# Modulation rows by way of DRAM in a two-layer hybrid block: loads instead of diagonal matmuls, squares and weight splits moved

## The chip, the cores and the metric

The kernel runs on one core of one Trainium2 chip. The metric is the device time of one execution in microseconds (us), lower is better. Five engines work side by side and are joined by semaphores alone: TensorE (PE), VectorE (DVE), ScalarE (ACT), GpSimd (POOL) and SyncE (SP, which issues the loads and stores).

## The reference, cut to what matters

Two layers; each computes from a conditioning vector six rows of 1,024 numbers for each of two streams (512 latent tokens, 256 context tokens). These rows shift, scale and gate the tokens:

```python
mod_lat = (cond_lat @ w_mod[l] + b_mod[l])[:, None, :]
sh1, sc1, gt1, sh2, sc2, gt2 = jnp.split(mod_lat, 6, axis=-1)
...
x = x + gt1 * _merge(...)                               # m @ w_out at its end
...
h2 = _rmsnorm(x, g_norm2[l]) * (1.0 + sc2) + sh2        # ctx likewise, in the first layer
...
f = _peer(tok, ...)                                     # 16 experts of each of 8 heads per token
x = x + gt2 * f
```

`_rmsnorm` divides a token by the root of the mean of its squares. The change touches how `gt1`, `sc2`, `sh2` and `gt2` come to stand in all 128 partitions, where the squares of the second norm are summed, and which engine prepares two of the eight blocks of `w_out`.

## The kernel before, in words

Tokens lie in tiles of 128, one token a partition, 1,024 features along it: `c.xs` holds six tiles (`NT`, four latent and two context). The kernel is a list of phases (`build`, L2651). Between two phases all engines meet at a barrier, so the times of the phases add up; inside one, each engine runs its own instruction list in order.

Matrix products run in three passes of halves: each fp32 operand is cut by ScalarE into a rounded high part (L297, L2397) and by VectorE or GpSimd into the rest, the low part (`split`, L263). `SplitRing` (L271) does so for weight blocks of 128x1024: `load` issues the loads on SP, `round_ahead` rounds on ScalarE, `split` subtracts on GpSimd; `prepare` (L319) does both on GpSimd (L294 is the rounding, L263 the rest).

- `phase_mod` (L750, first layer) and `phase_mod_beside` (L892, second layer, with a share of the first layer's expert gathers beside it) multiply the conditioning by `w_mod` and end in `c.mod`, the modulation values with the features on the partitions: 128 x 48 columns x 2 streams (L882, L1005). Two more VectorE instructions form (1 + scale) x gain in `c.ab` (L887, L1010).
- `Rows` (L2242) turns such a column into a row in every partition. Per 128 features, VectorE multiplies the identity by the column (L2258), TensorE multiplies ones by that diagonal (L2268); four diagonals are in turn, and after eight of them ScalarE copies 1,024 columns from PSUM (L2275).
- `phase_out` (L2370) makes the rows `gt1` with `Rows` (two in layer 0, one in layer 1), cuts the merged activations into halves (ScalarE L2397, VectorE L263), rounds eight blocks of `w_out` (ScalarE L297), splits them (GpSimd L263), and multiplies (L2415). The first 24 matmuls (first tile, half of the columns) wait for four split blocks, the next for all eight (L2410). VectorE scales by `gt1` (L2432) and adds to `c.xs` (L2435).
- `phase_norm2` (L2442) squares the tiles on ScalarE with a running sum (`act_norm`, L1019), makes six rows in layer 0 and three in layer 1 with `Rows` (L2258, L2268, L2275), then the mean on VectorE (L1037), the root on ScalarE (L1029), its reciprocal (L1039), and only then goes through the tiles: VectorE multiplies (L2491) and adds (L2494), TensorE transposes (L2507), ScalarE rounds (L2476), VectorE splits from PSUM (L263). GpSimd prepares four blocks of `wq` meanwhile.
- `phase_experts` and the `..._beside` phases gather the experts: one indirect load per expert slot and token tile (L466), dotted by VectorE (L637) and summed by TensorE (L518).

The order inside each engine is written out by hand.

Of the kernel before, what the change touches and what calls it, by code (L numbers as in the profile page):

```python
# [19 lines left out]
F32 = mybir.dt.float32  # L20
# [146 lines left out]
class Chip:  # L167

    def __init__(self, nc, ctx, io):  # L170
# [12 lines left out]
        self.ab = sb("ab", [P, 2, KD, 2])  # L183
        self.stat = sb("stat", [P, 2, 16])
        self.psum = ctx.enter_context(nc.psum_tensor("psum", [P, 8 * 512], F32))
        self.xs = self.at(0, NT, D)
# [84 lines left out]
class SplitRing:  # L271
# [38 lines left out]
    def split(self, eng, engine=None, blocks=None):  # L310

        nc = self.c.nc
        for n in range(self.ahead, len(self.blocks)) if blocks is None else blocks:
            s, kt = n % self.slots, self.blocks[n][1]
            eng.wait_ge(self.high_ready, n - self.ahead + 1)
            split(nc, engine or nc.gpsimd, self.high[:, s, 0:kt], self.low[:, s, 0:kt],
                  self.raw[:, s, 0:kt]).then_inc(self.ready, 1)
# [432 lines left out]
def phase_mod(c, layer, lay):  # L750
# [14 lines left out]
    rows = c.at(178, 2, 512)  # L765
# [3 lines left out]
    with Phase(nc) as ph:  # L769
# [9 lines left out]

        @ph.block.sync  # L780
        def _(sp):
            sp.dma_start(c.cols[:], io["cols"][layer]).then_inc(cols_in, 16)
            mlp.sync(sp)
            for n in range(2 * chunks):
# [3 lines left out]
                if n >= RAW and x_loads:  # L788
                    sp.dma_start(*x_loads.pop(0)).then_inc(x_in, 16)

        @ph.block.scalar
        def _(act):
# [26 lines left out]
            keep(chunks - 1)  # L819

# [7 lines left out]
        def _(pe):  # L828
# [25 lines left out]
            turn(chunks - 1)  # L854

        @ph.block.vector
        def _(dve):
# [28 lines left out]
            for n, (sc, g) in enumerate(((SC1, C_G1), (SC2, C_G2))):  # L886
                st.do(nc.vector.scalar_tensor_tensor(  # L887
                    out=c.ab[:, n], in0=c.mod[:, sc:sc + KD], scalar=1.0,
                    in1=c.cols[:, g:g + KD].unsqueeze(2).to_broadcast([P, KD, 2]), op0=ALU.add, op1=ALU.mult))

def phase_mod_beside(c, layer, lay, share, moves):  # L892
# [9 lines left out]
    rows, sel = c.at(189, 2, 512), c.at(184, 2)  # L902
    TURNED = 3 * 512
    with Phase(nc, gathers=True) as ph:
# [5 lines left out]
        moved = ph.sem("moved")  # L910

        @ph.block.sync
        def _(sp):
# [8 lines left out]
            sp.wait_ge(moved, 16 * len(moves))  # L922

        @ph.block.scalar
        def _(act):
# [14 lines left out]
            keep(n_all // 2 - 1)  # L940

# [13 lines left out]
        def _(pe):  # L955
# [31 lines left out]
            turn(n_all // 2 - 1)  # L987

        @ph.block.vector
        def _(dve):  # L990
# [18 lines left out]
            for n, (sc, g) in enumerate(((SC1, C_G1), (SC2, C_G2))):  # L1009
                st.do(nc.vector.scalar_tensor_tensor(  # L1010
                    out=c.ab[:, n], in0=c.mod[:, sc:sc + KD], scalar=1.0,
                    in1=c.cols[:, g:g + KD].unsqueeze(2).to_broadcast([P, KD, 2]), op0=ALU.add, op1=ALU.mult))
# [6 lines left out]
def act_norm(c, act, tiles, sq, ms, root, between=None):  # L1019
# [6 lines left out]
    if between is not None:  # L1026
        between(act)
# [4 lines left out]
def dve_norm(c, dve, st, tiles, sq, ms, root):  # L1032
# [3 lines left out]
    dve.wait_ge(sq, n)  # L1036
# [10 lines left out]
def phase_norm1(c, layer):  # L1047
# [8 lines left out]
    with Phase(nc) as ph:  # L1056
# [21 lines left out]
        def _(dve):  # L1078
# [5 lines left out]
            for j, (k, s) in enumerate(jobs):  # L1084
                dve.wait_ge(turned, j + 1)
                nc.vector.tensor_scalar(c.hT[:, k, span[s]], c.bank(j % 8, (L_LAT, L_CTX)[s]), c.ab[:, 0, k, s:s + 1],
# [17 lines left out]
def phase_norm1_apart(c, tiles, s, into, xn, junk, ring_of, by_vector, share, moves=()):  # L1104
# [6 lines left out]
    with Phase(nc, gathers=share.experts is not None) as ph:  # L1111
# [39 lines left out]
        def _(dve):  # L1151
# [9 lines left out]
            for k in range(KD):  # L1161
                share.vector(dve, k + 1)
                dve.wait_ge(turned, k + 1)
                nc.vector.tensor_scalar(value_at[:, k], c.bank(k % 4, n_tiles * P), c.ab[:, 0, k, s:s + 1],
# [1077 lines left out]
class Rows:  # L2242

    def __init__(self, c, ph, wanted):

        self.c, self.wanted, self.n_all = c, wanted, len(wanted) * KD  # L2250
        self.diag = c.at(197, 4, P)
        self.made, self.spread, self.kept = (ph.sem(s) for s in ("diagonals_made", "rows_spread", "rows_kept"))

    def vector(self, dve):
        for n in range(self.n_all):
            if n >= 4:
                dve.wait_ge(self.spread, n - 3)
            self.c.nc.vector.tensor_scalar(self.diag[:, n % 4], self.c.ident[:], self.wanted[n // KD][0](n % KD), None,  # L2258
                                           ALU.mult).then_inc(self.made, 1)

    def tensor(self, pe):
        for n in range(self.n_all):
            w = n // KD
            pe.wait_ge(self.made, n + 1)
            if n % KD == 0 and w >= 4:
                pe.wait_ge(self.kept, w - 3)
            at = (w % 4) * 1024 + (n % KD) * P
            self.c.nc.tensor.matmul(self.c.psum[:, at:at + P], self.c.ones[:], self.diag[:, n % 4], start=True,  # L2268
# [484 lines left out]
```

## Time and profile before

| | us |
|---|---|
| median of three runs | 5551.96 (5547.89 to 5558.19) |
| profiled execution | 5560.93 |
| its span, first to last instruction | 5559.0 |
| TensorE / VectorE / ScalarE / GpSimd busy | 3805.2 / 3349.7 / 2002.9 / 2014.7 |
| mean granted TensorE clock | 0.82 of full speed |

The profile is one execution, taken by the hardware profiler. A row of its timeline gives the start in us from the span's start, the duration in us (of several merged instructions together, with their count behind an x), the engine, the line of the kernel, the operation, what it writes and reads, and in brackets how long the engine had been idle and what released it. SPq is the instruction queue of SyncE. A busy share over the whole span mixes phases with very different limits; here the rows of single phases are read.

### The profile page before, as it was taken

To read this page: it belongs to the slowest core of one execution; us is meant where nothing else is said; L and a number is where in the kernel's file an instruction comes from. 1 tells how busy PE (TensorE), PEld (TensorE's weight loads), DVE (VectorE), ACT (ScalarE), POOL (GpSimd) and SP (SyncE) were. 2 spreads that over 40 slices of the span, in tenths; PEclk is the share of its full clock that TensorE was granted. 3 is DMA by queue.
4 is the path that set the end of the run, shared out by engine and by line. 5 is a ranking of instruction groups with operands and counts; after the bars stand their busy time and mean duration, and the time that the engine had idled before them with its cause. 6 is when DMAs were issued, how large, how long until landed. Compare 5 with 4: busy or idle time off the path is not lost. (4 is left out here: it accounts for less than half of the span.)

```text
span 5559.0 us, 59850 instructions
## 1 busy us (share of the span) xinstructions
PE 3805.2 (68%) x19548; PEld 1872.1 (34%) x19548; DVE 3349.7 (60%) x7118; ACT 2002.9 (36%) x5166; POOL 2014.7 (36%) x1537
## 2 busy tenths in 40 slices
PE   6899879977555555555567767688976555555554
PEld 3686348866111111111122234356853111111111
DVE  6623451232777777777677777654134777777776
ACT  5422012222343343434344344405223434343343
POOL 4121002221444444444474345401423444444443
PEclk8999989988777777777778889889978777776777
DMA  5011001111999999999998989811216999999998
GB/s 232 16 50 61 4 27 63 63 46 38 421 419 411 416 412 417 416 415 413 368 360 357 361 340 358 322 50 37 98 52 247 419 410 420 410 414 415 412 416 344
DMA packets 228372, 1521.85 MB, mean 274 GB/s; under 512 B 25876, under 2 KB 26260, under 8 KB 56028
## 3 DMA queue, kind: packets, MB, share of 16 engines
q0 software_dynamic: 184320, 1342.26, 59.1%
q1 hardware_dynamic: 43740, 175.77, 8.5%
q8 instruction: 154, 2.52, 0.2%
q14 instruction: 158, 1.29, 0.1%
HBM read 1506.92 MB, written 11.01 MB: 273 GB/s over the span
## 5 line engine op out<-in xcount | busy, mean ns | idle before, releaser
L518 PE MATMUL psum<-arena 64*64 64x512 f32 x10240 | 1769.7, 825 | 1288.6 <-ACT arena L497 1286.2
L466 POOL DMA_INDIRECT arena<-in_uv,arena x1280 | 1455.5, 1137 | 1756.6 <-PE psum L518 1373.2
L637 DVE SCALAR_TENSOR_TENSOR arena<-arena 128x1024 f32<-128x1024 f32 x1280 | 1628.4, 1272 | 747.7 <-DMA arena<-in_uv,arena 720.5
L518 PEld LDWEIGHTS psum<-arena 64*64 64x64 f32 x10240 | 418.0, 169 | 2583.2 <-ACT arena L497 1988.7
L1503 PE MATMUL psum<-view_at,view_at 128*128 128x512 f32 (+1 forms) x4896 | 968.0, 359 | 22.3 <-PEq L164 12.6
L263 POOL TENSOR_TENSOR view_at<-view_at,view_at 128x1024 fp32r<-128x1024 f32 (+1 forms) x196 | 455.0, 2331 | 1407.2 <-ACT view_at L297 1364.7
L486 ACT ACTIVATE arena<-arena 128x1 f32<-128x1 f32 x1280 | 258.2, 202 | 1864.9 <-DVE arena L637 1860.1
L1503 PEld LDWEIGHTS psum<-view_at,view_at 128*128 128x128 f32 x4896 | 814.6, 191 | 195.9 <-issue 65.6
L497 ACT ACTIVATE arena<-arena 128x64 f32<-128x64 f32 x1280 | 445.1, 348 | 55.2 <-PE psum L518 13.3
L490 ACT ACTIVATE arena<-arena 128x1 f32<-128x1 f32 x1280 | 376.8, 294 | 46.7 <-ACT arena L486 0.4
L297 ACT ACTIVATE view_at<-view_at 128x1024 fp32r<-128x1024 f32 (+1 forms) x176 | 163.3, 938 | 322.4 <-DMA view_at<-in_w_in 182.3
L2364 DVE TENSOR_TENSOR view_at<-view_at,psum 128x768 f32<-128x768 f32 (+1 forms) x48 | 39.4, 821 | 376.6 <-PE psum L1503 376.6
L263 DVE TENSOR_TENSOR view_at<-view_at,view_at 128x2048 fp32r<-128x2048 f32 (+5 forms) x102 | 170.6, 1696 | 85.2 <-ACT view_at L2330 36.1
L2415 PE MATMUL psum<-view_at,view_at 128*128 128x512 f32 x480 | 115.5, 404 | 32.4 <-POOL view_at L263 18.8
L2199 ACT ACTIVATE arena<-psum 128x256 f32<-128x256 f32 (+2 forms) x17 | 7.2, 421 | 300.6 <-PE psum L2188 300.0
L975 PE MATMUL psum<-view_at,cond 128*4 128x512 f32 x192 | 61.9, 445 | 75.8 <-ACT view_at L934 50.2
L2415 PEld LDWEIGHTS psum<-view_at,view_at 128*128 128x128 f32 x480 | 93.8, 196 | 53.7 <-issue 29.6
L486 ACT ACT_TABLE_LOAD x85 | 109.1, 1283 | 1.5
L1223 PE MATMUL psum<-view_at,view_at 128*128 128x256 f32 (+1 forms) x528 | 93.8, 339 | 17.4 <-PEq L164 17.4
L637 DVE DVE_READ_ACCUMULATOR arena<-arena 128x1 f32 x1280 | 104.9, 82 | 0.0
L477 ACT ACT_TABLE_LOAD x80 | 102.6, 1283 | 2.7 <-PEq L164 1.3
L540 DVE MAX8 arena<-arena 128x8 f32<-128x128 f32 (+1 forms) x240 | 81.5, 340 | 35.5 <-DVE arena L538 1.0
(239 smaller groups left out, 3617.9 us busy)
## 6 DMA issues: line engine op xcount, KB each, us to landing
view_at<-in_w_in SPq DMA_DIRECT2D x108, 512.0 KB, 5.9
view_at<-in_w_mod SPq DMA_DIRECT2D x48, 1024.0 KB, 9.6
arena<-in_uv,arena POOLq DMA_INDIRECT x1280, 11.7
view_at<-in_w_br SPq DMA_DIRECT2D x48, 256.0 KB, 2.6
view_at<-in_w_out SPq DMA_DIRECT2D x16, 512.0 KB, 7.9
view_at<-in_wq SPq DMA_DIRECT2D x16, 512.0 KB, 5.1
keep_spectrum<-arena SPq DMA_DIRECT2D x18, 256.0 KB, 7.5
arena<-in_dft SPq DMA_DIRECT2D x1, 4096.0 KB
```

What stands on the lines that cost most here:

```text
L263: return eng.tensor_tensor(lo, x, hi.bitcast(F32), ALU.subtract)
L297: self._high(act, lambda out, x: self.c.nc.scalar.activation(out, x, ACT.Copy), n)
L466: nc.gpsimd.indirect_dma_start(out=self.slots[i % self.ring], out_offset=None, in_=self.table, in_offset=bass.IndirectOffsetOnAxis(ap=self ...
L477: nc.scalar.activation(self.exps[:, u % 2], self.topc, ACT.Exp, bias=self.small[:, u % 2, 0:1], accum_out=self.small[:, u % 2, 1:2]).then_ ...
L486: nc.scalar.activation(self.gelus[:, q, k:k + 1], self.dots[:, q, k:k + 1], ACT.Gelu).then_inc(self.act_steps, 1)
L490: nc.scalar.activation(self.scaled[:, q, k:k + 1], self.gelus[:, q, k:k + 1], ACT.Copy, scale=self.probs[:, q, k:k + 1]).then_inc(self.act ...
L497: nc.scalar.activation(self.diag[:, i % 4], self.ident2, ACT.Copy, scale=self.scaled[:, q, k:k + 1]).then_inc(self.diag_ready, 1)
L518: last = nc.tensor.matmul(self.c.psum[tokens, at:at + 512], self.diag[rows, k % 4], self.slots[k % self.ring][rows, D + h * 512:D + (h + 1 ...
L637: nc.vector.scalar_tensor_tensor(out=self.junk, in0=self.slots[i % self.ring][:, 0:D], scalar=1.0, in1=self.h2_turned if i % 2 else self.h ...
L1223: last = nc.tensor.matmul(out, h[:, k, at], m[:, lo:hi, k, :], start=(k == 0 and i == 0), stop=(k == KD - 1 and i == 2))
L1503: last = nc.tensor.matmul(c.psum[:, at + lo:at + hi], a[:, k], b[:, k, lo:hi], start=(k == 0 and i == 0), stop=(k == kt - 1 and i == 2))
L2415: last = nc.tensor.matmul(c.bank(2 * (t % 4) + h), a[:, k, t * P:(t + 1) * P], b[:, 4 * h:4 * h + 4, k, :], start=(k == 0 and i == 0), sto ...
```

## The change

1. At the end of both modulation phases, (1 + scale) x gain of the second norm overwrites its scale in `c.mod`. TensorE transposes `c.mod` for each stream, ScalarE copies 48 x 256 from PSUM, and SP stores the two streams (48 x 128 each) in a DRAM tensor and waits for the stores.
2. `Rows` goes. Each row is loaded from DRAM into all 128 partitions (`spread_row`): `gt1` and the rows of the second norm in `phase_out`, behind the loads of `w_out` on SP's queue; `gt2` in `phase_norm2`, behind the loads of `wq`.
3. `phase_out` squares each tile on ScalarE after its addition; `phase_norm2` starts with the mean.
4. VectorE splits blocks 2 and 3 of `w_out` (counted from 0), after the halves of the activations; GpSimd splits the other six. TensorE's first 24 matmuls wait for two blocks of GpSimd and two of VectorE, the next for all.

The diff, cut to its core:

```diff
 # phase_mod and phase_mod_beside
+        def keep_rows(sp):
+            sp.wait_ge(rows_made, 1)
+            for s in range(2):
+                sp.dma_start(c.mod_rows[layer][s], turned_rows[0:N_MOD, s]).then_inc(rows_stored, 16)
+            sp.wait_ge(rows_stored, 32)
...
             keep(chunks - 1)
+            act.wait_ge(mod_turned, 2)
+            nc.scalar.activation(turned_rows[0:N_MOD], c.psum[0:N_MOD, 0:2 * P].rearrange("p (s q) -> p s q", s=2),
+                                 ACT.Copy).then_inc(rows_made, 1)
...
             turn(chunks - 1)
+            pe.wait_ge(mod_ready, 2)
+            for s in range(2):
+                nc.tensor.transpose(c.psum[0:N_MOD, s * P:(s + 1) * P], c.mod[:, :, s], c.ident[:]).then_inc(mod_turned, 1)
...
+                nc.vector.scalar_tensor_tensor(
+                    out=c.mod[:, sc:sc + KD] if n else c.ab[:], in0=c.mod[:, sc:sc + KD], scalar=1.0,
...
+def spread_row(c, layer, base, s):
+    row = c.mod_rows[layer][s:s + 1, base:base + KD].rearrange("a k q -> a (k q)")
+    return row.to_broadcast([P, D])
...
 # phase_out
-        gt1 = Rows(...)
             ring.load(sp, None)
+            for s in range(streams):
+                sp.dma_start(rows[s], spread_row(c, layer, GT1, s)).then_inc(gate_in[s], 16)
+            for s in range(streams):
+                sp.dma_start(rows_a[s], spread_row(c, layer, SC2, s)).then_inc(norm_in, 16)
+                sp.dma_start(rows_b[s], spread_row(c, layer, SH2, s)).then_inc(norm_in, 16)
+            sp.wait_ge(norm_in, 32 * streams)
...
-            ring.split(pool)
+            ring.split(pool, blocks=(0, 1, 4, 5, 6, 7))
...
-                if k == 3:
-                    gt1.scalar(act)
             ring.round_ahead(act, -1, proj)
+            for t in range(nt):
+                act.wait_ge(steps, t + 1)
+                if t >= 2:
+                    act.wait_ge(sq, t - 1)
+                nc.scalar.activation(junk[:, t % 2], c.xs[:, t], ACT.Square, accum_out=c.stat[:, 0, t:t + 1]).then_inc(sq, 1)
...
-                        pe.wait_ge(ring.ready, 4 * h + 4)
+                        pe.wait_ge(ring.ready, 6 if h else 2)
+                        pe.wait_ge(w_by_vector, 2)
...
-            dve.wait_ge(gt1.kept, len(gt1.wanted))
+            ring.split(dve, nc.vector, (2, 3), w_by_vector)
             for t in range(nt):
+                if t in (0, NT_LAT):
+                    dve.wait_ge(gate_in[t // NT_LAT], 16)
...
 # phase_norm2
-        mod_rows = Rows(c, ph, wanted)
             ring.load(sp, None)
+            for s in range(2 if full else 1):
+                sp.dma_start(c.at(128 + 4 * s, D), spread_row(c, layer, GT2, s)).then_inc(gate_in, 16)
+            sp.wait_ge(gate_in, 32 if full else 16)
...
-            act_norm(c, act, tiles, sq, ms, root, between=mod_rows.scalar)
+            act.wait_ge(ms, 1)
+            nc.scalar.activation(c.stat[:, 1, 0:len(tiles)], c.stat[:, 1, 0:len(tiles)], ACT.Sqrt).then_inc(root, 1)
...
-            mod_rows.vector(dve)
-            dve_norm(c, dve, st, tiles, sq, ms, root)
-            dve.wait_ge(mod_rows.kept, len(wanted))
+            dve_norm(c, dve, st, tiles, None, ms, root)
```

## Rows read from the trace of the kernel before

**Rows 1.** Costliest groups: line, engine, operation, count, busy us, mean ns, idle before

```profile
L637 DVE SCALAR_TENSOR_TENSOR arena<-arena 128x1024 f32<-128x1024 f32 x1280 | 1628.4, 1272 | 747.7 <-DMA arena<-in_uv,arena 720.5
```

**Rows 2.** Timeline of the second norm's phase, layer 0

```profile
1223.95 0.87 DVE L2258 TENSOR_SCALAR arena<-ident,ab 128x128 f32<-128x128 f32 x4 [0.78 <-PEq L164]
...
1226.84 14.85 DVE L2258 TENSOR_SCALAR arena<-ident,mod 128x128 f32<-128x128 f32 x16
...
1227.12 1.04 POOL L294 CAST view_at<-view_at 128x1024 fp32r<-128x1024 f32 x1 [68.28 <-DMA view_at<-in_wq]
...
1228.23 2.41 POOL L263 TENSOR_TENSOR view_at<-view_at,view_at 128x1024 fp32r<-128x1024 f32 x1
...
1252.24 1.28 DVE L2491 SCALAR_TENSOR_TENSOR arena<-arena,stat 128x1024 f32<-128x1024 f32 x1
1253.56 1.23 DVE L2494 TENSOR_TENSOR arena<-arena 128x1024 f32<-128x1024 f32 x1
...
1254.93 1.94 PE L2507 MATMUL psum<-ident,arena 128*128 128x128 f32 x8 [5.53 <-DVE arena L2494]
...
1261.56 1.22 DVE L263 TENSOR_TENSOR view_at<-psum,view_at 128x1024 fp32r<-128x1024 f32 x1
```

**Rows 3.** The same phase in layer 1

```profile
4116.65 0.87 DVE L2258 TENSOR_SCALAR arena<-ident,ab 128x128 f32<-128x128 f32 x4 [0.78 <-PEq L164]
...
4138.74 1.28 DVE L2491 SCALAR_TENSOR_TENSOR arena<-arena,stat 128x1024 f32<-128x1024 f32 x1
```

**Rows 4.** Timeline of the last kernel phase, the final norm

```profile
5547.54 1.04 ACT L1025 ACTIVATE arena<-arena 128x1024 f32<-128x1024 f32 x1
...
5548.69 1.28 ACT L1029 ACT_TABLE_LOAD   x1
...
5550.43 4.87 DVE L2609 SCALAR_TENSOR_TENSOR arena<-arena,stat 128x1024 f32<-128x1024 f32 x4
```

**Rows 5.** Timeline of the output phase, layer 0

```profile
1129.80 3.04 ACT L2397 ACTIVATE view_at<-view_at 128x768 fp32r<-128x768 f32 x4 [5.89 <-PEq L164]
...
1133.36 7.03 DVE L263 TENSOR_TENSOR view_at<-view_at,view_at 128x768 fp32r<-128x768 f32 x8
...
1137.90 7.67 ACT L297 ACTIVATE view_at<-view_at 128x1024 fp32r<-128x1024 f32 x8
1139.02 19.81 POOL L263 TENSOR_TENSOR view_at<-view_at,view_at 128x1024 fp32r<-128x1024 f32 x8 [32.22 <-ACT view_at L297]
...
1149.62 7.10 PE L2415 MATMUL psum<-view_at,view_at 128*128 128x512 f32 x24 [15.61 <-POOL view_at L263]
...
1158.89 61.76 PE L2415 MATMUL psum<-view_at,view_at 128*128 128x512 f32 x264 [2.17 <-POOL view_at L263]
```

**Rows 6.** The same phase in layer 1

```profile
4049.02 2.19 ACT L2397 ACTIVATE view_at<-view_at 128x512 fp32r<-128x512 f32 x4 [4.11 <-PEq L164]
...
4056.31 18.61 POOL L263 TENSOR_TENSOR view_at<-view_at,view_at 128x1024 fp32r<-128x1024 f32 x8 [20.38 <-ACT view_at L297]
...
4065.69 8.23 PE L2415 MATMUL psum<-view_at,view_at 128*128 128x512 f32 x24 [13.54 <-issue]
...
4074.97 38.37 PE L2415 MATMUL psum<-view_at,view_at 128*128 128x512 f32 x168 [1.05 <-POOL view_at L263]
```

**Rows 7.** Timeline of the first norm's phase: VectorE and GpSimd splits side by side

```profile
102.90 5.12 POOL L263 TENSOR_TENSOR view_at<-view_at,view_at 128x1024 fp32r<-128x1024 f32 x2 [12.15 <-ACT view_at L297]
103.37 2.44 DVE L263 TENSOR_TENSOR view_at<-view_at,view_at 128x512 fp32r<-128x512 f32 x1
```

**Rows 8.** Timeline: SyncE's first loads after layer 0's modulation phase

```profile
98.42 2.72 SPq L289 DMA_DIRECT2D view_at<-in_w_in  x6
```

**Rows 9.** DMA issues: operation, count, KB each, median us to landing

```profile
keep_spectrum<-arena SPq DMA_DIRECT2D x18, 256.0 KB, 7.5
arena<-in_g_final SPq DMA_DIRECT2D x1, 512.0 KB, 3.6
```

**Rows 10.** SyncE's own waits: us in total, times, longest us

```profile
SPq L161 <- DMA out<-arena: 2.6, 1, 2.6
```

More of the change, by code:

```diff
@@ L182, in __init__ @@
         self.mod = sb("mod", [P, N_MOD, 2])
-        self.ab = sb("ab", [P, 2, KD, 2])
+        self.ab = sb("ab", [P, KD, 2])
         self.stat = sb("stat", [P, 2, 16])
         self.psum = ctx.enter_context(nc.psum_tensor("psum", [P, 8 * 512], F32))
+        self.mod_rows = [nc.dram_tensor(f"mod_rows{layer}", (2, N_MOD, P), F32).ap() for layer in range(DEPTH)]
         self.xs = self.at(0, NT, D)
@@ L308, in round_ahead, with split @@
                 self.round_one(act, n)
-    def split(self, eng, engine=None, blocks=None):
+    def split(self, eng, engine=None, blocks=None, done=None):
         nc = self.c.nc
@@ L910, in phase_mod_beside, with keep_rows @@
         moved = ph.sem("moved")
+        mod_ready, mod_turned, rows_made, rows_stored = (ph.sem(s) for s in (
+            "mod_ready", "mod_turned", "rows_made", "rows_stored"))
+        def keep_rows(sp):
+            sp.wait_ge(rows_made, 1)
+            for s in range(2):
+                sp.dma_start(c.mod_rows[layer][s], turned_rows[0:N_MOD, s]).then_inc(rows_stored, 16)
+            sp.wait_ge(rows_stored, 32)
         @ph.block.sync
@@ L987, in _ @@
             turn(n_all // 2 - 1)
+            pe.wait_ge(mod_ready, 2)
+            for s in range(2):
+                nc.tensor.transpose(c.psum[0:N_MOD, s * P:(s + 1) * P], c.mod[:, :, s], c.ident[:]).then_inc(mod_turned, 1)
         @ph.block.vector
@@ L2239, in _, with norm_rows @@
                     nc.vector.tensor_tensor(out, tmp[1 + i][:, 0:width], gate, ALU.mult).then_inc(kept, 1)
[L2242 to L2268, printed above, removed]
-                                    stop=True).then_inc(self.spread, 1)
-        pe.wait_ge(self.kept, len(self.wanted))
-    def scalar(self, act):
-        for w, (_, dst) in enumerate(self.wanted):
-            act.wait_ge(self.spread, (w + 1) * KD)
-            self.c.nc.scalar.activation(dst, self.c.psum[:, (w % 4) * 1024:(w % 4 + 1) * 1024], ACT.Copy).then_inc(self.kept, 1)
+def spread_row(c, layer, base, s):
+    row = c.mod_rows[layer][s:s + 1, base:base + KD].rearrange("a k q -> a (k q)")
+    return row.to_broadcast([P, D])
+def norm_rows(c):
+    return [c.at(140, D), c.at(148, D)], [c.at(144, D), c.at(112, D)]
 def phase_merge(c, layer, lay):
@@ L2379, in phase_out @@
     with Phase(nc) as ph:
-        gt1 = Rows(c, ph, [((lambda s: lambda k: c.mod[:, GT1 + k, s:s + 1])(s), rows[s]) for s in range(2 if full else 1)])
+        streams = 2 if full else 1
+        rows_a, rows_b = norm_rows(c)
+        junk = c.at(24, 2, D)
+        sq, gate_in, norm_in = ph.sem("squares_summed"), [ph.sem(f"gate_landed{s}") for s in range(streams)], ph.sem("norm_rows_landed")
         ring = SplitRing(c, ph, [(io["w_out"][layer][b], KD) for b in range(KD)], slots=KD)
         w = ring.high, ring.low
-        m_rounded, m_split, proj, scaled, steps = (ph.sem(s) for s in (
-            "m_high_ready", "m_split", "projected", "scaled", "dve_steps"))
+        m_rounded, m_split, w_by_vector, proj, scaled, steps = (ph.sem(s) for s in (
+            "m_high_ready", "m_split", "w_split_by_vector", "projected", "scaled", "dve_steps"))
         @ph.block.sync
```

47 lines of the change are left out of this document (22 added, 25 removed).

## The prediction

> **What bounds the kernel now.** I read the costliest groups first. Three quarters of the span are expert gathers: VectorE's 1,280 dot products are busy 1628.4 us and idle 747.7 us before that, 720.5 of it for the gathered rows to land [rows 1]. The change touches none of this, so no share of busy time over the span says what it is worth. It touches six phases, and since every phase ends in a barrier of all engines, a phase that gets shorter by 1 us shortens the kernel by 1 us. So I read the timelines of these phases, and in each looked for the wait that ends last.
>
> In the second norm of layer 0 the phase starts at 1223.95, and the tiles start (L2491) at 1252.24: 28.3 us in which VectorE and TensorE make diagonals [rows 2]. Most of that is one row of the timeline: 16 diagonals that take 14.85 us, where four take 0.87 [rows 2]. They run beside GpSimd's preparation of `wq`, which starts at 1227.12. In layer 1 the same stretch is 4138.74 - 4116.65 = 22.1 us for half of the rows [rows 3].
>
> In the output phase the rows cost little; there TensorE waits for GpSimd's splits of `w_out`. Layer 0: GpSimd 1139.02 and 19.81 us for eight blocks, TensorE's first 24 matmuls at 1149.62, the second half at 1158.89, released by GpSimd, after which it runs through for 61.76 us [rows 5]. Layer 1: GpSimd from 4056.31 for 18.61, TensorE at 4065.69 and 4074.97 [rows 6].
>
> **Part 1, the second norm.** Removed: the squares on ScalarE and all diagonals. What is late next is the root: mean on VectorE beside ScalarE's table load, root, reciprocal. The final norm shows this chain: table load at 5548.69, first tile at 5550.43, 1.75 us [rows 4]. The rows of scale and shift landed a phase earlier, the gate is read only by the experts. So the tiles start 28.3 - 1.75 = 26.5 us earlier in layer 0, and 22.1 - 1.75 = 20.35 earlier in layer 1; together 46.9.
>
> Not all of it stays. Until now GpSimd was done with `wq` before the tiles started; now both run together, because the first block still lands 3.2 us after the phase starts (1227.12 - 1223.95) [rows 2] and the tiles start at 1.75. VectorE's multiplication (1.28) and addition (1.23) each read two operands in SBUF [rows 2], and the trace shows such work in turns with GpSimd, not beside it: in the first norm a VectorE split of half the size, 128x512, takes 2.44 us while GpSimd's first split runs, ends at 105.81, and GpSimd's second ends only at 108.02 [rows 7]. So a waiting VectorE instruction comes first when GpSimd's ends, and then GpSimd's next. VectorE's split from PSUM (1.22) [rows 2] reads one operand in SBUF; I take it to run beside GpSimd. GpSimd needs four times 1.04 + 2.41 = 13.8 us. Of these, four PSUM splits cover 4 x 1.22 = 4.9 in either layer, and 8.9 us lengthen the tiles' loop, twice: 17.8. The bounds are 0 (no conflict) and 13.8 each (all of GpSimd's work in the way). I take 8.9, since the row of 14.85 us shows that little slips through. Net gain: 46.9 - 17.8 = 29.1 us.
>
> The Trainium skill ("SBUF — State Buffer", section Who interferes with whom) says that a VectorE instruction with two SBUF inputs and a GpSimd instruction that reads SBUF exclude each other, the second to issue blocked to the end of the first. By that rule the lower bound of 0 above has no place, and the trace agrees (2.44 us, rows 7). The page does not say who is next when both wait.
>
> **Part 2, the output phase.** Times from the phase's start. Layer 0: ScalarE rounds eight activation blocks without the copies of rows between, 8 x 3.04 / 4 = 6.1 us; then one weight block each 7.67 / 8 = 0.96 [rows 5]. VectorE's eight activation splits, 7.03 / 8 = 0.88 each, now start at 0.9 and stream to 7.9; GpSimd's first split waits for that, as it did before (19.81 us against 18.61 in layer 1) [rows 5, 6]. A split takes GpSimd 18.61 / 8 = 2.33 [rows 6], VectorE 1.23 (as its addition of that size, rows 2). In turns: GpSimd block 0 to 10.2, VectorE blocks 2 and 3 (rounded by 9.0 and 9.9) to 12.7, GpSimd block 1 to 15.0, four more to 24.3. The first matmuls start at 15.0 and last 7.1, to 22.1; the second half starts at 24.3 in place of 1158.89 - 1129.8 = 29.1 [rows 5]: 4.8 gained. Layer 1: rounding 8 x 2.19 / 4 = 4.4, GpSimd from 5.5, six blocks and two of VectorE, 5.5 + 14.0 + 2.5 = 22.0, against 4074.97 - 4049.02 = 25.95 [rows 6]: 4.0 gained. With no turns at all it would be 2.5 more in each.
>
> The missing diagonals leave TensorE idle for longer ahead of its first 24 matmuls, which took 7.10 and 8.23 us [rows 5, 6]. GpSimd's four later blocks last 9.3 us, so 1 us more is hidden in either layer; beyond that I allow 1.5 us per layer.
>
> The broadcast loads stand behind `w_out` on SP's queue, so they delay none of its blocks. The nearest row is the final gain, one row of DRAM to 128 partitions: 512 KB in 3.6 us [rows 9]. Layer 0 has six such loads here, 22 us even one after another, and VectorE needs the first two only after TensorE's first tile, at some 29 us; the others have the whole phase. The two `gt2` loads of layer 0's second norm, behind four `wq` blocks, land within 3.2 + 6 x 3.6 = 25 us at worst; the phase lasts 1.75 + 6 x (1.28 + 1.23 + 1.22) + 8.9 = 33. In layer 1 one load lands by 21 of 25.6 us. SP's waits for them have only the barrier behind them. Cover gone, such a load would cost its 3.6. I put all loads at nothing.
>
> The squares of all tiles but the last run while TensorE multiplies. The last follows the last addition: from the start of such a square to the next instruction on ScalarE are 5548.69 - 5547.54 = 1.15 us [rows 4], with the semaphore 1.2. Twice: 2.4 lost.
>
> Net of part 2: 4.8 + 4.0 - 2.4 = 6.4 us.
>
> **Part 3, the way through DRAM.** This is new at the end of both modulation phases, and all engines stand at the barrier behind it: nothing covers it. Two transposes, an eighth of 1.94 us each [rows 2], 0.5; a ScalarE copy of a quarter of the square's columns, 0.4; two issues on SP, 2.72 / 6 = 0.45 each [rows 8], 0.9; the landing of a small store; four semaphore steps of 0.05 to 0.1 us, 0.2. No row has a store of 24 KB. The last store of the output held SP 2.6 us [rows 10]; the stores of 256 KB among the gathers took 7.5 [rows 9]. In layer 1 the gathers pause at this point, so I take 2.6 in both; the upper end is 7.5, the lower 0. Sum 4.6 us each, 9.2 together; no gain is possible, as this follows the phase's last step. Behind SP's wait nothing is queued but the barrier.
>
> The Trainium skill ("DMA: Bandwidth & Descriptors", section Anatomy of one DMA) gives 2.0 us plus the bytes over 436 GB/s, fitted on GpSimd's queue; by that estimate the store takes 2.1, and the whole change would gain 1 us more. No row here shows a transfer of that size to DRAM.
>
> **Sum.** 29.1 + 6.4 - 9.2 = 26.3 us. The profiled execution, 5560.93 (span 5559.0), would become 5534.6. It lies 0.16% above the median, so I take the same difference from the median: 5551.96 - 26.3 = 5525.7 us.
>
> **Rivals.**
> - No turns: GpSimd and VectorE hardly hinder each other in the second norm. Gain 26.3 + 17.8 + 5.0 = 49.1, 5503 us. For it: the tiles' loop has semaphore waits in which GpSimd can slip in. Against: rows 7 and the 14.85 us [rows 2].
> - GpSimd in the way throughout, and stores slow: the loops of the second norm grow by 13.8 each, the stores take 7.5: gain 26.3 - 9.8 - 9.8 = 6.7, 5545 us. For it: VectorE's loop is a chain, so each turn lost is lost time. Against: VectorE's PSUM splits, and the pause of the gathers.
> - Slower than before: the gathers slow down. Two new buffers in DRAM stand among the tables, and 1,280 gathers [rows 1] hold most of the time. From 26.3 / 1280 = 0.021 us more per gather the gain is gone; at 0.04 us, 51 us, the time is 5577. For it: VectorE waits 720.5 us for landings [rows 1], so each delay shows. Against: no instruction of the gathers changes, and the runs of before agree within 0.2%.
> - That the rows aren't what the second norm waits for I hold for excluded: VectorE starts its tiles only behind them in its own order, and squares and `wq` were done.
>
> **How the numbers follow.** Forecast 0.66, no turns 0.17, in the way 0.12, slower gathers 0.05. A measurement of this kernel tells about 0.2%, 11 us, from no change; so faster means below 5541. Faster: the first two and the third of the third case that stops short of its end, 0.87; the same: the rest of it and a little of the last, 0.09; slower 0.04. The range reaches nearly to the second case and the third: 5505 to 5544.
>
> **What would show it.** Right: no gap of over 2 us ahead of the first L2491; a loop of the tiles some 9 us longer, with GpSimd's four blocks stretched beyond 13.8; TensorE's second half of the output phase some 24 and 22 us into it; 4 to 5 us more between the last modulation value and the next phase. Wrong: a wait of VectorE for a row of DRAM, a first norm2 tile later than 3 us into its phase, or gather phases that change by over 10 us.

## The result, and the profile after

| us | before | after | ratio |
|---|---|---|---|
| median, first comparison (six runs each) | 5551.51 | 5520.56 | 0.9944 [0.9927, 0.9961] |
| median, second comparison (nine and five runs) | 5552.57 | 5517.56 | 0.9936 [0.9923, 0.995] |
| span of the profiled execution | 5559.0 | 5533.9; in the second comparison 5515.7 | |

The kernel is faster, by 31.0 and 35.0 us of the medians. The forecast was 26.3 us and 5525.7.

Since phases end in a barrier, I compared the two traces by the length of each phase, from the clearing of the semaphores at one barrier to the next. Worked out from the traces, in us:

| phase | before | after | second profile of after |
|---|---|---|---|
| modulation, layer 0 | 95.04 | 97.41 | 97.60 |
| output, layer 0 | 94.10 | 88.38 | 88.38 |
| second norm, layer 0 | 53.57 | 34.42 | 34.42 |
| query, layer 0 | 92.63 | 93.19 | 93.26 |
| output, layer 1 | 67.58 | 64.62 | 65.01 |
| second norm, layer 1 | 40.20 | 26.25 | 26.26 |
| query, layer 1 | 61.46 | 63.12 | 61.65 |

These phases change by -37.2 us in the first profile of after, and by -38.0 in the second; with 3.2 us at the end of layer 1's modulation (below) that is -34.0 and -34.8. The spans differ by 25.1 and 43.3 us. The remainders, +8.9 and -8.5, lie in phases whose instructions the change doesn't touch; the first spectrum phase alone takes 58.12 us before and 61.83 and 58.50 after. So two profiles mislead by up to 9 us here, while the touched phases repeat within 2 us and agree with the medians.

**The second norm, layer 0.** The timeline of after, beside [rows 2]: start, duration, engine, line, operation, idle time before and its releaser.

```profile
1225.62 1.28 ACT L2492 ACT_TABLE_LOAD   x1 [0.73 <-PEq L164]
...
1227.38 1.28 DVE L2508 SCALAR_TENSOR_TENSOR arena<-arena,stat 128x1024 f32<-128x1024 f32 x1
1228.70 1.22 DVE L2511 TENSOR_TENSOR arena<-arena 128x1024 f32<-128x1024 f32 x1
1228.90 1.91 POOL L295 CAST view_at<-view_at 128x1024 fp32r<-128x1024 f32 x1 [67.93 <-DMA view_at<-in_wq]
1229.84 2.06 DVE L2508 SCALAR_TENSOR_TENSOR arena<-arena,stat 128x1024 f32<-128x1024 f32 x1
...
1230.89 3.20 POOL L264 TENSOR_TENSOR view_at<-view_at,view_at 128x1024 fp32r<-128x1024 f32 x1
1231.93 3.25 DVE L2511 TENSOR_TENSOR arena<-arena 128x1024 f32<-128x1024 f32 x1
...
1234.04 2.03 POOL L295 CAST view_at<-view_at 128x1024 fp32r<-128x1024 f32 x1
1235.10 1.21 DVE L264 TENSOR_TENSOR view_at<-psum,view_at 128x1024 fp32r<-128x1024 f32 x1
...
1236.15 2.34 POOL L264 TENSOR_TENSOR view_at<-view_at,view_at 128x1024 fp32r<-128x1024 f32 x1
1236.23 3.34 DVE L2508 SCALAR_TENSOR_TENSOR arena<-arena,stat 128x1024 f32<-128x1024 f32 x1
...
1258.08 1.22 DVE L264 TENSOR_TENSOR view_at<-psum,view_at 128x1024 fp32r<-128x1024 f32 x1 [1.98 <-ACT view_at L2495]
```

The 28.3 us of [rows 2] ahead of the first tile are 1.8. Then the two engines take turns: GpSimd's rounding ends at 1230.81, VectorE's multiplication at 1231.90, GpSimd's split at 1234.09, VectorE's addition at 1235.18. The last of these last 3.20 and 3.25 us where alone they take 2.34 and 1.22. The split from PSUM (L264, one operand in SBUF) stays at 1.21. GpSimd's four blocks stretch to 20.1 us (1228.90 to 1249.03). From the first multiplication to the last split are 31.9 us, 7.4 more than the 24.5 of the kernel before. In layer 1 the loop takes 23.8 instead of 17.3, 6.4 more.

**The output phase, layer 0,** beside [rows 5]:

```profile
1137.23 5.97 ACT L2413 ACTIVATE view_at<-view_at 128x768 fp32r<-128x768 f32 x8 [5.90 <-PEq L164]
...
1143.11 6.00 ACT L298 ACTIVATE view_at<-view_at 128x1024 fp32r<-128x1024 f32 x6
...
1146.07 5.67 DVE L264 TENSOR_TENSOR view_at<-view_at,view_at 128x1024 fp32r<-128x1024 f32 x2 [0.94 <-ACT view_at L298]
...
1151.84 7.97 PE L2434 MATMUL psum<-view_at,view_at 128*128 128x512 f32 x24 [17.32 <-DVE view_at L264]
1161.03 2.35 PE L2434 MATMUL psum<-view_at,view_at 128*128 128x512 f32 x9 [1.22 <-POOL view_at L264]
...
1222.47 1.23 DVE L2455 TENSOR_TENSOR arena<-arena 128x1024 f32<-128x1024 f32 x1
1223.73 1.06 ACT L2419 ACTIVATE arena<-arena 128x1024 f32<-128x1024 f32 x1 [9.67 <-DVE arena L2455]
1224.69 0.19 ACT L2419 ACTIVATION_READ_ACCUMULATOR arena<-arena 128x1 f32 x1
```

TensorE's second half starts 1161.03 - 1137.23 = 23.8 us into the phase, 5.3 earlier than in [rows 5], and is still released by GpSimd. VectorE's two blocks take 2.8 us each, in turns with GpSimd. At the end the last square adds 1224.88 - 1223.70 = 1.2 us.

Layer 1 goes another way. There the phase starts at 4039.46:

```profile
4050.30 10.53 POOL L264 TENSOR_TENSOR view_at<-view_at,view_at 128x1024 fp32r<-128x1024 f32 x4 [0.76 <-ACT view_at L298]
...
4054.03 10.29 PE L2434 MATMUL psum<-view_at,view_at 128*128 128x512 f32 x36 [16.73 <-DVE view_at L264]
```

TensorE's first half waits for VectorE's second block, 14.6 us into the phase, and the second half follows it without a stop: its first matmul starts at 4061.43, 22.0 us in, when GpSimd's last split (to 4060.83) is already done.

**The way through DRAM,** at the end of layer 0's modulation, and the stores' row of the DMA issues (last number: us from issue to landing):

```profile
96.72 0.17 DVE L904 SCALAR_TENSOR_TENSOR mod<-mod,cols 128x16 f32<-128x16 f32 x1
96.95 0.63 PE L871 MATMUL psum<-ident,mod 128*48 128x128 f32 x2 [1.67 <-DVE mod L904]
97.61 0.38 ACT L832 ACTIVATE arena<-psum 48x256 f32<-48x256 f32 x1 [3.61 <-PE psum L871]
98.02 0.80 SPq L787 DMA_DIRECT2D mod_rows<-arena  x2
100.88 0.36 SPq L290 DMA_DIRECT2D view_at<-in_w_in  x1
```

```profile
mod_rows<-arena SPq DMA_DIRECT2D x4, 24.0 KB, 1.5
```

From the last modulation value to the next phase's first load are 100.88 - 96.72 = 4.2 us; before it was 1.0 (the last value's instruction starts at 97.46, the load at 98.42 [rows 8]). So the trip adds 3.2 us, and as much in layer 1 (4.2 for 1.0). SyncE's waits for the loads of rows, 41.4 us in four, have nothing behind them but the barrier:

```profile
SPq L161 <- DMA arena<-mod_rows: 41.4, 4, 14.6
```

### The profile page after: what moved, and what is told of

Its sections match the earlier page's. It is cut to its first block and busy times, and to the rows that moved or that the text cites. A ratio compares the mean times of both kernels' runs of the same rounds, so it can differ in the third digit from the quotient of the medians.

```text
span 5533.9 us, 59392 instructions
## 1 busy us (share of the span) xinstructions
PE 3791.7 (69%) x19360; PEld 1846.2 (33%) x19360; DVE 3320.5 (60%) x7026; ACT 1993.6 (36%) x5156; POOL 2023.3 (37%) x1533
## 5 line engine op out<-in xcount | busy, mean ns | idle before, releaser
L1535 PE MATMUL psum<-view_at,view_at 128*128 128x512 f32 (+1 forms) x4896 | 971.2, 359 | 21.4 <-PEq L164 11.6
L264 POOL TENSOR_TENSOR view_at<-view_at,view_at 128x1024 fp32r<-128x1024 f32 (+1 forms) x192 | 454.0, 2373 | 1367.3 <-ACT view_at L298 1330.7
L264 DVE TENSOR_TENSOR view_at<-view_at,view_at 128x2048 fp32r<-128x2048 f32 (+5 forms) x106 | 179.3, 1714 | 88.0 <-ACT view_at L2337 36.7
```

The costliest lines, as they stand in the source:

```text
L264: return eng.tensor_tensor(lo, x, hi.bitcast(F32), ALU.subtract)
L1535: last = nc.tensor.matmul(c.psum[:, at + lo:at + hi], a[:, k], b[:, k, lo:hi], start=(k == 0 and i == 0), stop=(k == kt - 1 and i == 2))
```

## The experiments

Single runs below differ by several us in phases that no edit touches, so each verdict goes by the phases that the edit touches. All edits are made to the kernel after, but for the third one's. "After" with a phase length is the table above.

**The change again, timed in five rounds.**

> The changed kernel as it is, for its spread and for a second profile. The profiled execution of it gained 25.1 us of span, the median of its runs 31. Of the span, phases that the change touches gained 32 us net, and phases that it does not touch (the convolution branches, the first long-convolution spectrum, the gathers) lost some 7. If that loss is chance, a second profile shows those phases within 1 us of the kernel before and the touched phases within 0.5 us of the first profile; if the change causes it (new buffers in DRAM), the loss of 1.6 and 3.7 us in the convolution and spectrum phases of layer 0 stands again. Ratio to before: 0.994 to 0.996.

5517.56 us, and the phase lengths of the table's last column. Of the two losses in phases that the change leaves alone, the 3.7 us of the spectrum phase didn't come again. The 1.6 us of the convolution branches did (214.73 us before, 216.38 and 216.35 after), but the kernels below, which don't touch that phase either, take 214.7 to 214.8 us in four cases and 216.2 to 216.4 in four. So the new buffers in DRAM don't set it, and I count it as no part of the change. The size of the gain stands between 31 and 35 us, some 5 to 9 above the forecast.

**Are the longer loops of the second norm GpSimd's turns?** Here GpSimd starts `wq` only after the tiles.

```diff
 # phase_norm2, gpsimd
+            pool.wait_ge(low, len(tiles))
             ring.prepare(pool)
```

> The changed kernel, but GpSimd prepares the four blocks of wq only after the last tile of the second norm. Theory (GpSimd and VectorE take turns at SBUF): the loop from the first multiplication to the last split falls from 31.9 to 24.5 us in layer 0 and from 23.8 to 17.4 in layer 1, as it was before the change; the four blocks then stand alone, 13.9 us, so the phase grows by 6.5 and 7.5 us and the kernel by 14. Rival (the loop is longer because rows are read that the DMA wrote, or because the gate loads run beside it): the loops stay at 31.9 and 23.8, and the kernel grows by 28.

```profile
1225.59 1.28 DVE L2509 SCALAR_TENSOR_TENSOR arena<-arena,stat 128x1024 f32<-128x1024 f32 x1
1226.90 1.22 DVE L2512 TENSOR_TENSOR arena<-arena 128x1024 f32<-128x1024 f32 x1
1228.05 1.28 DVE L2509 SCALAR_TENSOR_TENSOR arena<-arena,stat 128x1024 f32<-128x1024 f32 x1
...
1248.79 1.22 DVE L264 TENSOR_TENSOR view_at<-psum,view_at 128x1024 fp32r<-128x1024 f32 x1 [1.98 <-ACT view_at L2496]
1250.08 1.04 POOL L295 CAST view_at<-view_at 128x1024 fp32r<-128x1024 f32 x1 [90.87 <-DVEq L161]
1251.20 2.34 POOL L264 TENSOR_TENSOR view_at<-view_at,view_at 128x1024 fp32r<-128x1024 f32 x1
```

Without GpSimd every instruction has its own duration again, and the loop takes 24.4 us (17.3 in layer 1). The surplus, 7.5 and 6.5 us against this run, is GpSimd's; the rows that the DMA wrote and the gate loads are still there, so the rival falls. But its 13.5 us then stand alone behind the tiles: the phases are 40.66 and 33.48 us, 6.2 and 7.2 longer than with turns. Turns cost about half of what the work costs in the open.

**How much of the old 28.3 us was GpSimd too?** The same wait in the kernel before.

> The kernel before, with the same delay of GpSimd's four blocks. It splits the 28.3 and 22.1 us ahead of the first tile in diagonals and GpSimd's hindrance. Theory: eight undisturbed diagonals take 1.8 us, so layer 0 needs 6 x 1.8 and 3.5 for the root, 14 to 16 us, and layer 1 some 9; the other 12 to 13 us in each layer were GpSimd's, and the diagonals were only half of what the change removed there. Rival (the chain VectorE, TensorE, ScalarE sets the pace of the diagonals whatever GpSimd does): the stretch stays within 3 us of 28.3 and 22.1.

```profile
1230.03 4.34 DVE L2258 TENSOR_SCALAR arena<-ident,mod 128x128 f32<-128x128 f32 x16
...
1243.15 1.28 DVE L2492 SCALAR_TENSOR_TENSOR arena<-arena,stat 128x1024 f32<-128x1024 f32 x1
```

The 16 diagonals that took 14.85 us [rows 2] take 4.34. The stretch ahead of the first tile shrinks from 28.3 to 15.8 us, in layer 1 from 22.1 to 10.4. So 12.5 and 11.7 us were GpSimd in VectorE's way. Of the rest the root's chain keeps 1.75 in the kernel after; 14.0 and 8.7 were the diagonals. The phases, 54.81 and 42.26 us, are no shorter than before, as `wq` now follows. Moving GpSimd's work behind the tiles gains nothing as long as the diagonals stay.

**What do VectorE's two blocks of `w_out` give?** GpSimd splits all eight again.

```diff
 # phase_out
-            ring.split(pool, blocks=(0, 1, 4, 5, 6, 7))
+            ring.split(pool)
...
-            ring.split(dve, nc.vector, (2, 3), w_by_vector)
```

> The changed kernel, but all eight blocks of w_out split by GpSimd again, first half after four. Theory (the two engines take turns, so a block moved from GpSimd to VectorE saves only 2.33 - 1.23 = 1.1 us; the rest of the output phase's gain is that ScalarE starts rounding w_out 2 to 3 us earlier without the row copies): the second half of the matmuls starts 26.5 us into the output phase in layer 0 and 24.1 in layer 1, in place of 24.2 and 22.3, and the kernel is 4 us longer. Rival (the two engines' splits run side by side and the whole gain is the moved blocks): 29.5 and 26.3 us, the kernel 9 us longer.

```profile
1140.58 19.36 POOL L264 TENSOR_TENSOR view_at<-view_at,view_at 128x1024 fp32r<-128x1024 f32 x8 [29.95 <-ACT view_at L298]
...
1159.99 9.59 PE L2433 MATMUL psum<-view_at,view_at 128*128 128x512 f32 x41 [0.91 <-POOL view_at L264]
```

The second half starts 26.4 us into the phase (1159.99 - 1133.58; 24.1 in layer 1), 2.6 and 2.1 later than after; the phases are 90.97 and 66.86, 2.6 and 1.9 to 2.2 longer. The moved blocks give half of the earlier start. The other half, 2.7 of layer 0's 5.3 us, comes without them: ScalarE no longer copies rows between the roundings, and rounds `w_out` from 5.9 us into the phase (1143.11 - 1137.23, after) where it began at 8.1 [rows 5], and GpSimd's eight splits take 19.36 us in place of 19.81.

**What do squares per tile give?** The second norm squares again, as before.

```diff
 # phase_out
-            for t in range(nt):
-                ...
-                nc.scalar.activation(junk[:, t % 2], c.xs[:, t], ACT.Square, ...)
 # phase_norm2
-            act.wait_ge(ms, 1)
-            nc.scalar.activation(c.stat[:, 1, 0:len(tiles)], ..., ACT.Sqrt).then_inc(root, 1)
+            act_norm(c, act, tiles, sq, ms, root)
...
-            dve_norm(c, dve, st, tiles, None, ms, root)
+            dve_norm(c, dve, st, tiles, sq, ms, root)
```

> The changed kernel, but the squares stand in the second norm again, ahead of the root. Theory: the output phases lose the 1.2 us of the last square; the second norm waits for its squares, 1.04 us each and the sum's reading, 6.5 us in layer 0 and 4.4 in layer 1, and the root's table load 1.3 comes after them; its first tile starts 8.2 and 6.1 us into the phase, in place of 1.8. GpSimd's first block then runs ahead of the tiles, so some of that is given back. The kernel grows by some 6 us: net 3 to 4 in layer 0 and 2 in layer 1. Rival (the squares were hidden anyway, the rows alone mattered): the kernel stays within 1 us, and the output phases get 1.2 us shorter.

```profile
1227.81 0.34 DVE L1069 TENSOR_SCALAR stat<-stat 128x6 f32<-128x6 f32 x1 [7.14 <-ACT arena L1058]
```

VectorE waits 7.14 us for squares; the first tile comes 8.2 us into the phase (6.0 in layer 1). The second norms grow by 4.4 and 3.7 us, less than the 6.4 and 4.3 by which the tiles start later, as GpSimd uses the time; the output phases shrink by 1.2 and 1.6. Of the 1.6 only 1.2 follow TensorE's last matmul; the rest is an earlier start, which in layer 1 varies by 0.9 us among runs that don't touch it. Net, the moved squares give 5.4 to 5.8 us.

**Can the turns be made shorter?** ScalarE rounds the `wq` blocks between the tiles, and GpSimd has the splits alone.

```diff
 # phase_norm2
-            ring.prepare(pool)
+            ring.split(pool)
...
+                for n in ((0, 1), (2,), (3,), (), (), ())[t]:
+                    ring.round_one(act, n)
```

> The changed kernel, but ScalarE rounds the four blocks of wq in the second norm (two ahead of its first tile, then one a tile), and GpSimd only splits them. It takes four GpSimd instructions of 1.04 us out of the turns at SBUF. Theory: the loop's surplus of 7.4 and 6.4 us falls by up to 4 us, to 3.5 to 5 in either layer, and the kernel gains 4 to 7 us. Rival (the surplus is set by the number of turns of the long splits alone, 2.34 us each): the loops stay within 1 us of 31.9 and 23.8.

```profile
1227.07 13.19 POOL L264 TENSOR_TENSOR view_at<-view_at,view_at 128x1024 fp32r<-128x1024 f32 x4 [69.03 <-ACT view_at L298]
```

The second norms are 2.3 and 1.3 us shorter, 3.5 together: below the theory's lower end, and more than the 1 us a layer that the rival allows. The surplus is still 5.2 us in each. GpSimd's four splits still take 13.19 us in place of 4 x 2.34 = 9.4, by their turns.

**What if VectorE splits all of `w_out`?**

```diff
 # phase_out
-            ring.split(pool, blocks=(0, 1, 4, 5, 6, 7))
+            pass
...
-            ring.split(dve, nc.vector, (2, 3), w_by_vector)
+            ring.split(dve, nc.vector)
```

> The changed kernel, but all eight blocks of w_out are split by VectorE, none by GpSimd, first half of the matmuls after four. Theory (the engines take turns, so a block on VectorE costs 1.2 us and on GpSimd 2.33, whoever else runs): the last block is split 18 us into the output phase in layer 0 and some 16 in layer 1, where the loads of w_out set the pace at 1.28 us a block; the second half starts right behind the first, at 20 to 21 us in layer 0 and 18 to 19 in layer 1, in place of 24.2 and 22.3; the kernel gains 6 to 8 us. Rival (the two engines help each other): the second half starts later than 24.2 and 22.3.

```profile
1130.10 16.12 DVE L264 TENSOR_TENSOR view_at<-view_at,view_at 128x768 fp32r<-128x768 f32 x16 [1.59 <-ACT view_at L2413]
...
1141.73 10.44 PE L2433 MATMUL psum<-view_at,view_at 128*128 128x512 f32 x37 [15.21 <-DVE view_at L264]
```

VectorE does all sixteen splits in 16.12 us, and TensorE runs through from 12.5 us into the phase (1141.73); the stop of 1.22 us ahead of the second half is gone. The second half starts 19.8 us into the phase, and 17.1 in layer 1, earlier than expected. The output phases are 84.25 and 59.76 us, 4.1 and 4.9 to 5.3 shorter than after: 9 us or a little more, above the expected 6 to 8. The kernel takes 5503.80 in its one run.

**What does the wait for the store cost?** One transpose, one copy and one store, for which only the output phase waits. The tensor in DRAM is laid out so that a row comes in pieces of 512 bytes.

```diff
 # phase_mod and phase_mod_beside
-            for s in range(2):
-                sp.dma_start(c.mod_rows[layer][s], turned_rows[0:N_MOD, s]).then_inc(rows_stored, 16)
-            sp.wait_ge(rows_stored, 32)
+            sp.dma_start(c.mod_rows[layer].rearrange("j s q -> (j s) q"), c.turned_rows[0:2 * N_MOD]).then_inc(c.rows_stored, 16)
...
 # phase_out, sync
+            sp.wait_ge(c.rows_stored, 16 * (layer + 1))
```

> The changed kernel, but the modulation phases do not wait for their stores; the output phase of the same layer waits ahead of its first row load. Both streams are turned by one transpose and stored in one piece, so the rows are read back in eight pieces of 512 bytes. Theory: the first modulation phase gets 1.9 us shorter, from 97.5 to 95.6 (the landing and one of two issues), and the second likewise; the output phases do not change, since the rows still land before they are needed. Rival (the stores' cost is in the transposes and the copy, not in the wait): under 0.7 us shorter.

```profile
95.92 0.17 DVE L901 SCALAR_TENSOR_TENSOR mod<-mod,cols 128x16 f32<-128x16 f32 x1
...
96.93 0.33 SPq L787 DMA_DIRECT2D mod_rows<-turned_rows  x1
98.20 0.80 SPq L292 DMA_DIRECT2D view_at<-in_w_in  x2
...
1132.94 5.28 SPq L2394 DMA_DIRECT2D arena<-mod_rows  x2
```

The last row beside the same one of after:

```profile
1141.84 1.04 SPq L2400 DMA_DIRECT2D arena<-mod_rows  x2
```

From the last modulation value to the next phase are 2.3 us, in place of 4.2: 1.9 gained, in layer 1 too. The output phase is as long as after (88.34), though SP's issues of the first two row loads last 5.28 us in place of 1.04: they are needed late.

**Does the query phase lose TensorE's clock?** Eight to ten matmuls of the identity by ones follow each tile's transposes in the second norm; nothing reads what they write.

```diff
 # phase_norm2, tensor
+                if t >= 3:
+                    pe.wait_ge(low, t - 2)
+                for _ in range(10 if t == tiles[-1] else 8):
+                    nc.tensor.matmul(c.psum[:, ...], c.ident[:], c.ones[:], start=True, stop=True)
```

> The changed kernel, but TensorE multiplies into unused PSUM between the transposes of the second norm, 8 matmuls of 128 columns a tile and 10 after the last, whose results nobody reads. The diagonals used to keep it at work there; in the first profile of the changed kernel the granted clock of the first 10 us of layer 1's query phase was 0.68 where it was 0.84 before, and this phase took 63.12 us against 61.46. Theory (TensorE enters the query phase at the lower of its levels and stays there longer): the clock of those 10 us rises above 0.9, and the query phases fall to 91 to 92 and 60 to 61 us. Rival (the 1.7 us are chance, as the second profile with 61.65 suggests): query phases of 92 to 93.3 and 61.5 to 63 us whatever TensorE did before, and a second norm that is up to 2 us longer.

Busy time by windows (window, length, busy of PE, PEld, DVE, ACT, POOL, granted TensorE clock, DMA share, GB/s): the last 30 us of layer 0's second norm and the first 10 of its query phase, of before, of after and of this kernel.

```profile
1247.00:1277.00 30.00, 13.73 (x70) 11.33 (x68) 23.70 (x29) 9.68 (x10) 0.00 (x0) 0.63 0.00 1
1277.40:1287.40 10.00, 9.89 (x42) 8.31 (x43) 0.00 (x0) 0.00 (x0) 0.00 (x0) 0.75 0.00 1
```

```profile
1229.50:1259.50 30.00, 11.82 (x48) 9.42 (x48) 27.65 (x17) 6.14 (x6) 19.22 (x8) 0.50 0.18 70
1259.90:1269.90 10.00, 9.61 (x37) 7.97 (x38) 0.00 (x0) 0.00 (x0) 0.00 (x0) 0.70 0.00 1
```

```profile
1227.40:1257.40 30.00, 21.76 (x148) 20.62 (x148) 28.54 (x18) 6.14 (x6) 19.79 (x8) 0.83 0.23 84
1257.80:1267.80 10.00, 9.55 (x53) 8.43 (x54) 0.00 (x0) 0.00 (x0) 0.00 (x0) 1.00 0.00 1
```

The other runs show how much of this is chance. With GpSimd's splits, with VectorE's splits and with the later store the second norm's matmuls are those of after, and with `wq` behind the tiles they are too. Yet layer 0's query phase starts at 0.84, 0.83, 0.71 and 0.85 in these four and takes 91.85, 91.89, 93.29 and 91.96 us. So the added matmuls are worth 1.3 to 2.7 us in layer 0, and the missing diagonals can't be held for the slower start of after there.

**All four together:** `w_out` split by VectorE alone, `wq` rounded by ScalarE, the store waited for later, TensorE kept busy.

> The changed kernel with all blocks of w_out split by VectorE, the blocks of wq rounded by ScalarE in the second norm, the stores of the modulation rows waited for only in the output phase, and the matmuls of the warm run. If the effects add, the touched phases gain 9.3 + 3.5 + 3.8 = 16.6 us over the changed kernel, and the query phases 0 to 3: a median near 5502, ratio to before 0.990 to 0.992. Rival (they hinder each other: the added matmuls hold up the transposes, or ScalarE's rounding of wq comes too late): no better than the run with VectorE's splits alone, a median above 5508.

5500.01 us (5494.69 to 5509.12), against 5556.68 of before in the same comparison: a ratio of 0.990 [0.9883, 0.9916]. It beats both kernels, before by 1.0%, after by some 0.4% (0.990 against 0.9944 and 0.9936, from separate comparisons whose intervals don't touch). Whether it beats VectorE's splits alone, 5503.80 in one run, the times don't show; the phases say so. The phases carry the single gains over: 84.20 and 31.33 us in layer 0 (output, second norm), 24.12 for layer 1's second norm, 90.35 and 60.24 for the queries. Only layer 1's output phase, 61.55 us, is 1.8 longer than with VectorE's splits alone. There TensorE's first 50 matmuls take 14.1 us at a granted clock of 0.78, with VectorE's splits alone 12.7 at 0.89; why the clock was lower I didn't test.

## Why the prediction was right, and where it was off

The direction, the mechanism and the range held: 5520.56 lies between 5505 and 5544, 5 us under the forecast. By its steps, in us, positive where time is gained:

| step | forecast | measured |
|---|---|---|
| second norms start earlier | 26.5 + 20.35 | 26.5 + 20.3 |
| turns with GpSimd | -8.9 - 8.9 | -7.4 - 6.4 |
| output, second half earlier | 4.8 + 4.0 | 5.3 + 4.0 |
| output, TensorE at a higher clock | none | 1.6 in layer 0 |
| last squares | -1.2 - 1.2 | -1.2 - 1.2 |
| DRAM trip | -4.6 - 4.6 | -3.2 - 3.2 |
| query phases | none | -0.6 and -0.2 to -1.7 |
| sum | 26.3 | 32.8 and 34.3 |

The table of phases gives 34.0 and 34.8, mostly because the part of layer 0's modulation ahead of the stores was 0.8 and 0.6 us shorter in these two executions. The misses of the steps nearly all point the same way, to a larger gain, so the range didn't hold by errors that cancel.

**The start of the second norm** came as worked out from the final norm's chain [rows 4]: 1.76 and 1.75 us into the phase. No gap, and VectorE waits for no row of DRAM.

**The turns** are there, as [rows 7] said, and the rival without turns falls: its loops would be 24.4 and 17.3 us long. The size was too high by 4 us over both layers. The step counted GpSimd's 13.8 less four splits from PSUM. GpSimd's instructions alone are 4 x (1.04 + 2.34) = 13.5 us. In layer 0 three splits from PSUM fall into GpSimd's work, 3.6 us; in the loop without GpSimd VectorE also waits 0.66 us for ScalarE, and that wait is gone; so against that loop 9.2 us were to be lost, and 7.5 were. In layer 1 the tiles run out: GpSimd's last split runs its final 2.2 us with no addition left to hinder. The rest, some 1.7 us a layer, lies in the single turns: a GpSimd instruction holds VectorE some 0.3 us less than it lasts alone. The addition grows by 3.25 - 1.22 = 2.03 for a split of 2.34, the multiplication ahead of it by 2.06 - 1.28 = 0.78 for a rounding of 1.04. The Trainium skill ("SBUF — State Buffer", section Who interferes with whom) says that a VectorE instruction with at most one SBUF input, outside the 2-port modes, doesn't contend with GpSimd, and that one with two SBUF inputs contends with a GpSimd instruction that reads SBUF. The trace agrees with both: the split from PSUM stays at 1.21, the addition goes from 1.22 to 3.25.

**The output phase** was right in its working in layer 0: 23.8 us into the phase for the second half, where 24.3 were forecast. In layer 1 the 22.0 (22.4 in the second profile) agrees with the forecast by luck. The forecast let GpSimd's last split set it; that split was done 21.4 us in, and the start follows from the first half, which waited 14.6 us for VectorE's second block. VectorE's blocks cost 2.8 each in layer 0 instead of 1.23, since they too stand in turns, and GpSimd's work went on in the meantime. The gain that I missed is TensorE's: the gap ahead of the second half fell from 2.17 [rows 5] to 1.22, and the first 11 us behind it ran at a granted clock of 1.00, before at 0.84. The same 264 matmuls end 1.6 us sooner. It is no chance: they take 60.0 to 60.2 us in every kernel with the change, 61.8 and 61.7 in the two with `Rows`. Whether the shorter gap brings the clock isn't tested. Both windows, before and after:

```profile
1158.90:1169.90 11.00, 11.00 (x41) 8.93 (x42) 2.45 (x2) 0.00 (x0) 0.00 (x0) 0.84 0.00 0
```

```profile
1161.00:1172.00 11.00, 10.97 (x48) 9.10 (x49) 2.45 (x2) 1.15 (x2) 0.00 (x0) 1.00 0.01 1
```

The first 24 matmuls took 7.97 us for 7.10 [rows 5], within the 1.5 allowed and hidden behind GpSimd. In layer 1, where TensorE runs through, the 7.57 us of its first 24 (8.23 [rows 6]) are in the open. A cost in the query phase I had not put down; in layer 0 the measured 0.6 us lie within what the phase varies by itself (91.85 to 93.32 us in the runs without added matmuls). In layer 1 six of eight such runs with the change take 62.7 to 63.1 us and two 61.7, where the two kernels with diagonals take 61.5 and 61.8; some 1 us there may be the change's, and no run separates it.

**The DRAM trip** was 3.2 us where the sign was 4 to 5. Mis-sized was mainly one term, the landing, 1.1 of 1.4 us: I took 2.6 us from the last store of the output [rows 10], and the store of 24 KB landed in 1.5. By the figures of the Trainium skill ("DMA: Bandwidth & Descriptors", section Anatomy of one DMA), 2.0 us plus the bytes over 436 GB/s on GpSimd's queue, the estimate was 2.1. The measurement, on SyncE's queue, is below both. The upper end of 7.5 had been taken from stores of 256 KB, and nothing came near it.

**The loads at nothing** held: SP's waits for them have only the barrier behind them, and later and slower issues left the output phase at 88.34 us. **Slower gathers** didn't come: the two expert phases take 1562.78 and 1326.11 us before, 1562.82 and 1322.92 in the second profile of after; the 1566.62 of the first didn't repeat.

**From the profile to the median** the forecast took the same difference, and that was the weaker step for a reader of one trace: the profiled executions differ by 25.1 and 43.3 us where the change is worth some 34.

One reading ahead of the sum was off and carries nothing: the phases that gather experts take 3545 of 5559 us, 64% of the span and not three quarters.

## What to carry to other kernels

A row that every partition needs can be made once, stored, and read back broadcast: it cost 3.2 us of open path in each layer, 1.3 where only the output phase waits for the store, and took the diagonals from VectorE and TensorE, because the loads had a whole phase of cover. Before work is given to a second engine, look whether the two only take turns: GpSimd with six blocks and VectorE with two were slower than VectorE with all eight. To value a change of some tens of us in a kernel of several milliseconds, compare phase by phase between barriers; the spans of two executions mix in phases that nobody touched.

## What the runs showed of the hardware

- The turns are strict where VectorE has work with two operands in SBUF and GpSimd rounds (one operand) or splits (two): the one that waits runs as soon as the other's instruction ends, so a 1.22 us addition takes 3.25 with GpSimd's 2.34 in it, and GpSimd's 2.34 takes 3.20. Diagonals, made of the identity and a column, suffer too: 4.34 us for 16 without GpSimd, 14.85 beside it [rows 2].
- The clock granted to TensorE in the first 10 us of layer 0's query phase was 1.00 after the norms with 148 matmuls in their last 30 us, in both kernels that have them. After norms with 32 to 70 it lay between 0.70 and 0.85, and not in the order of their matmuls: 0.81 and 0.85 after 32, 0.70 to 0.84 after 48, 0.75 after 70. The added matmuls lengthened no phase and gave 1.3 to 2.7 us in this one.
- Row loads in pieces of 512 bytes held SP's queue for longer, but not by the pieces alone. Behind the eight loads of `w_out` such an issue lasted 0.65 to 5.6 us, against 0.33 to 0.66 in after, where a row lies in one piece; behind the four of `wq` it lasted 0.5 to 0.95, against 0.43 to 0.60. Why some are held so long the runs don't show.
